# A mixture kernel's expert stage: row choice moved from GpSimd to VectorE, merging of weights in two halves

### Which function is being tuned?

```python
def peer(x, w_q, sub_keys, expert_u, expert_v):
    ...
    q = (xt @ w_q).reshape(T, P_HEADS, 2, P_HALF)
    s = jnp.einsum('thcd,ckd->thck', q, sub_keys).astype(jnp.float32)
    v1, i1 = lax.top_k(s[:, :, 0], P_TOPK)
    v2, i2 = lax.top_k(s[:, :, 1], P_TOPK)
    cand = (v1[..., :, None] + v2[..., None, :]).reshape(T, P_HEADS, P_TOPK * P_TOPK)
    best, pos = lax.top_k(cand, P_TOPK)
    e_idx = (jnp.take_along_axis(i1, pos // P_TOPK, axis=-1) * P_KEYS
             + jnp.take_along_axis(i2, pos % P_TOPK, axis=-1))
    g = jax.nn.softmax(best, axis=-1)
    ...
        u = expert_u[eb]
        act = jax.nn.gelu(jnp.einsum('thkd,td->thk', u, xb).astype(jnp.float32), approximate=False)
        return jnp.einsum('thk,thkd->td', (gb * act).astype(xb.dtype), expert_v[eb])
    ...
```

### What was edited?

`choose` becomes a VectorE function, in three operations, called behind dots 4, 5, 8 and 9 of a pass; GpSimd only waits for its result. `weights` works on eight of the sixteen dots at a time: the first half behind dot 7, the second behind dot 15, and for pass 0 behind the routing of pass 1. Merging, turning and the value matmuls go in two halves with it, and ScalarE's gelu and copies likewise.

```diff
-            def choose(a, k):
-
-                at = slice(k, k + 4)
-                pool.wait_ge(counted, TOP * a + k + 4)
-                pool.tensor_scalar(last[:, a, at], copies[:, a, at], 1.0, None, ALU.is_equal).then_inc(v_chosen, 1)
-                pool.wait_ge(v_chosen, TOP * a // 2 + k // 2 + 1)
-                pool.tensor_scalar(away[:, a, at], last[:, a, at], -float(EXPERTS), float(EXPERTS), ALU.mult, ALU.add
-                                   ).then_inc(v_chosen, 1)
-                pool.wait_ge(v_chosen, TOP * a // 2 + k // 2 + 2)
-                pool.tensor_tensor(vidx[:, a, at], away[:, a, at], eidx[:, a, at], ALU.add).then_inc(v_ready, 1)
-                pool.wait_ge(v_ready, TOP * a // 4 + k // 4 + 1)
...
-                    choose(a, k)
+                    pool.wait_ge(v_ready, (TOP * a + k) // 4 + 1)
...
+            def gelu(a, h):
+
+                half = slice(8 * h, 8 * h + 8)
+                act.wait_ge(dot_done, TOP * a + 8 * h + 8)
+                act.activation(act_g[:, a, half], act_u[:, a, half], ACT.Gelu, scale=rs2).then_inc(gelu_done, 1)
+
+            def spread_out(a, h):
+
+                act.wait_ge(v_ready, 4 * a + 2 * h + 2)
+                for g in range(2 * h, 2 * h + 2):
+                    act.wait_ge(merge_mm, 4 * a + g + 1)
+                    act.activation(merged[:, g * BLK:(g + 1) * BLK], PS[0:PARTS * OWN, 4 + g, :], ACT.Copy
+                                   ).then_inc(merge_sb, 1)
+                for g in range(2 * h, 2 * h + 2):
+                    act.wait_ge(merge_turned, 4 * a + g + 1)
+                    for k in range(4 * g, 4 * g + 4):
+                        act.activation(spread[:, a, k, :], PS[:, 4 + g, (k % 4) * OWN:(k % 4 + 1) * OWN], ACT.Copy,
+                                       scale=last[:, a, k:k + 1]).then_inc(spread_done, 1)
...
-                for k in range(TOP):
-                    act.wait_ge(same_set, (2 * TOP - 1) * a + min(2 * k + 2, 2 * TOP - 1))
-                    rows_k = same[:, MASK_AT[k]:MASK_AT[k + 1]]
-                    act.activation(rows_k, rows_k, ACT.Copy, accum_out=copies[:, a, k:k + 1]).then_inc(counted, 1)
-                act.wait_ge(dot_done, TOP * (a + 1))
-                act.activation(act_g[:, a, :], act_u[:, a, :], ACT.Gelu, scale=rs2).then_inc(gelu_done, 1)
-                for g in range(5):
-                    if g < 4:
-                        act.wait_ge(merge_mm, 4 * a + g + 1)
-                        act.activation(merged[:, g * BLK:(g + 1) * BLK], PS[0:PARTS * OWN, 4 + g, :], ACT.Copy
-                                       ).then_inc(merge_sb, 1)
-                    if g == 0:
-                        act.wait_ge(v_chosen, TOP * (a + 1) // 2)
-                        continue
-                    act.wait_ge(merge_turned, 4 * a + g)
-                    for k in range(4 * g - 4, 4 * g):
-                        act.activation(spread[:, a, k, :], PS[:, 3 + g, (k % 4) * OWN:(k % 4 + 1) * OWN], ACT.Copy,
-                                       scale=last[:, a, k:k + 1]).then_inc(spread_done, 1)
+                for h in range(2):
+                    for k in range(8 * h, 8 * h + 8):
+                        act.wait_ge(same_set, (2 * TOP - 1) * a + min(2 * k + 2, 2 * TOP - 1))
+                        rows_k = same[:, MASK_AT[k]:MASK_AT[k + 1]]
+                        act.activation(rows_k, rows_k, ACT.Copy, accum_out=copies[:, a, k:k + 1]).then_inc(counted, 1)
+                    if h == 0:
+                        gelu(a, 0)
+                spread_out(a, 0)
+                gelu(a, 1)
+                spread_out(a, 1)
...
-                if g == 0:
-                    pe.wait_ge(parts_set, a + 1)
-                    pe.wait_ge(counted, TOP * (a + 1))
+                if g % 2 == 0:
+                    pe.wait_ge(parts_set, 2 * a + g // 2 + 1)
+                    pe.wait_ge(counted, TOP * a + 4 * g + 8)
...
-                merge(a, 0)
-                merge(a, 1)
-                turn_merged(a, 0)
-                merge(a, 2)
-                turn_merged(a, 1)
-                values(a, 0)
-                merge(a, 3)
-                turn_merged(a, 2)
-                values(a, 1)
-                turn_merged(a, 3)
+                for g in (0, 2):
+                    merge(a, g)
+                    merge(a, g + 1)
+                    turn_merged(a, g)
+                    turn_merged(a, g + 1)
+                    values(a, g)
+                    values(a, g + 1)
                 if a + 1 < QUADS:
                     name_columns(a + 1)
-                values(a, 2)
-                values(a, 3)
...
-            def weights(a):
-
-                dve.wait_ge(best_exp, a + 1)
-                step(dve.reciprocal(gsum[:, a, 1:2], gsum[:, a, 0:1]))
-                dve.wait_ge(gelu_done, a + 1)
-                step(dve.scalar_tensor_tensor(gate[:, a, 1, :], gate[:, a, 0, :], gsum[:, a, 1:2], act_g[:, a, :],
-                                              ALU.mult, ALU.mult))
-                left = gate[:, a, 1, :]
+            def weights(a, h):
+
+                half = slice(8 * h, 8 * h + 8)
+                if h == 0:
+                    dve.wait_ge(best_exp, a + 1)
+                    step(dve.reciprocal(gsum[:, a, 1:2], gsum[:, a, 0:1]))
+                dve.wait_ge(gelu_done, 2 * a + h + 1)
+                step(dve.scalar_tensor_tensor(gate[:, a, 1, half], gate[:, a, 0, half], gsum[:, a, 1:2],
+                                              act_g[:, a, half], ALU.mult, ALU.mult))
+                left = gate[:, a, 1, half]
                 for c in range(PARTS):
-                    step(dve.tensor_copy(piece[:, :, c], left))
+                    step(dve.tensor_copy(piece[:, half, c], left))
                     if c + 1 < PARTS:
-                        step(dve.tensor_tensor(rest[:, c, :], left, piece[:, :, c], ALU.subtract))
-                        left = rest[:, c, :]
+                        step(dve.tensor_tensor(rest[:, c, half], left, piece[:, half, c], ALU.subtract))
+                        left = rest[:, c, half]
                 if a:
                     dve.wait_ge(merge_mm, 4 * a)
-                dve.tensor_tensor(parts[:].rearrange("p k (c t) -> p (k c) t", c=PARTS),
-                                  piece[:].rearrange("p k c -> p (k c)").unsqueeze(2).to_broadcast([P, TOP * PARTS, OWN]),
-                                  diag.unsqueeze(1).to_broadcast([P, TOP * PARTS, OWN]), ALU.mult).then_inc(parts_set, 1)
+                dve.tensor_tensor(parts[:, half].rearrange("p k (c t) -> p (k c) t", c=PARTS),
+                                  piece[:, half].rearrange("p k c -> p (k c)").unsqueeze(2)
+                                  .to_broadcast([P, 8 * PARTS, OWN]),
+                                  diag.unsqueeze(1).to_broadcast([P, 8 * PARTS, OWN]), ALU.mult).then_inc(parts_set, 1)
+
+            def choose(a, g):
+
+                at = slice(4 * g, 4 * g + 4)
+                dve.wait_ge(counted, TOP * a + 4 * g + 4)
+                dve.tensor_scalar(last[:, a, at], copies[:, a, at], 1.0, None, ALU.is_equal)
+                step(dve.tensor_scalar(away[:, a, at], copies[:, a, at], 1.0, float(EXPERTS), ALU.is_gt, ALU.mult))
+                dve.tensor_tensor(vidx[:, a, at], away[:, a, at], name[:, a, at], ALU.add).then_inc(v_ready, 1)
...
                     dot(2 * TOP * a + n)
+                    if n in (4, 5, 8, 9):
+                        choose(a, (4, 5, 8, 9).index(n))
+                    if n == 7:
+                        weights(a, 0)
                     if n in (3, 7):
                         for k in range(2 * n - 6, 2 * n + 2):
                             later_copies(a, k)
-                weights(a)
 
             quad(0)
             routing(1)
+            weights(0, 1)
             quad(1)
+            weights(1, 1)
```

More of the change, by code:

```diff
@@ L208, in block_program @@
             last = sb(late, "last", [P, QUADS, TOP])
-            away = sb(late, "away", [P, QUADS, TOP], U32)
+            away = sb(late, "away", [P, QUADS, TOP])
             upto = sb(late, "upto", [P, P])
@@ L295, in block_program @@
         upto_set, named, name_rows, names_sb = sem("upto_set"), sem("named"), sem("name_rows"), sem("names_sb")
-        same_set, counted, v_chosen, v_ready, x2_added = (
-            sem("same_set"), sem("counted"), sem("v_chosen"), sem("v_ready"), sem("x2_added"))
+        same_set, counted, v_ready, x2_added = sem("same_set"), sem("counted"), sem("v_ready"), sem("x2_added")
         parts_set, merge_mm, merge_sb, merge_turned = (
```

### What does the profiler show before the change?

One profiled execution on the slowest core, in us unless ns is written; L12 is line 12 of the kernel. 1 busy time (PEld: TensorE's weight loads), 2 busy tenths in 40 slices (PEclk: granted clock), 3 DMA queues, 4 the chain that ended last, 5 costly groups with the idle time before them and its releaser, 6 DMA issues.

```text
span 722.8 us, 8059 instructions; the slowest of 8 cores (710.9 to 722.8 us)
## 1 busy us (share of the span) xinstructions
PE 539.0 (75%) x2684; PEld 363.4 (50%) x2684; DVE 584.0 (81%) x795; ACT 464.3 (64%) x659; POOL 135.7 (19%) x106
## 2 busy tenths in 40 slices
PE   0889899999888989998869888988585009700196
PEld 0767688878656666687845444434243005300051
DVE  2899798897999999898779888888789995199800
ACT  2777977786879888887677767777556702245020
POOL 1000000010010000000000000000076886548830
PEclk9999999999999999999788989999679558955588
DMA  8999999999999999999999999999899959999993
GB/s 251 343 308 333 341 345 345 325 337 347 342 336 346 343 339 348 344 331 338 342 342 340 342 332 344 342 340 341 293 318 343 338 199 300 344 342 344 324 326 155
DMA packets 33816, 235.55 MB, mean 326 GB/s; under 512 B 4719, under 2 KB 4991, under 8 KB 5207
## 3 DMA queue, kind: packets, MB, share of 16 engines
q1 hardware_dynamic: 24352, 174.75, 70.8%
q0 software_dynamic: 9424, 60.30, 24.7%
HBM read 242.16 MB, written 0.26 MB: 335 GB/s over the span
## 4 chain that ended last, share of the span: by engine, by line
PE 33%; DVE 31%; DMA 24%; issue 7%; ACT 5%; SPq 0%; POOL 0%; DVEq 0%; POOLq 0%; ACTq 0%
DMA raw<-in_units 16%; DVE wlo L1083 12%; PE PS L759 4%; PE PS L760 4%; DVE raw L1426 4%; PE PS L769 4%; PE PS L770 3%; DMA raw<-in_expert_u,eidx 3%; DVE same L1460 3%; DMA raw<-in_expert_v,vidx 3%; ACT whi L468 3%; PE PS L1021 2%; DVE gx L1426 2%; PE PS L814 2%; PE PS L754 2%
## 5 line engine op out<-in xcount | busy, mean ns | idle before, releaser
L1083 DVE TENSOR_TENSOR wlo<-raw,whi 128x1024 fp32r<-128x1024 f32 x328 | 389.7, 1233 | 40.5 <-ACT whi L468 26.4
L468 ACT ACTIVATE whi<-raw 128x1024 fp32r<-128x1024 f32 x328 | 333.8, 1053 | 103.8 <-DMA raw<-in_units 39.7
L759 PE MATMUL PS<-whi,xt 128*128 128x512 f32 x288 | 120.7, 419 | 10.8 <-DVE wlo L1083 10.5
L760 PE MATMUL PS<-wlo,xt 128*128 128x512 f32 x288 | 114.2, 396 | 0.0
L1021 PE MATMUL PS<-same,parts 128*96 128x512 bf16 (+1 forms) x80 | 21.2, 431 | 99.8 <-DVE parts L1444 99.8
L759 PEld LDWEIGHTS PS<-whi,xt 128*128 128x128 f32 x288 | 54.8, 190 | 31.7 <-DVE wlo L1083 14.5
L1021 PEld LDWEIGHTS PS<-same,parts 128*96 128x96 bf16 x80 | 11.5, 153 | 111.7 <-DVE parts L1444 101.7
L769 PE MATMUL PS<-whi,heads_t 128*64 128x512 f32 x128 | 57.4, 448 | 4.7 <-DVE wlo L1083 4.6
L760 PEld LDWEIGHTS PS<-wlo,xt 128*128 128x128 f32 x288 | 54.8, 190 | 8.8
L711 ACT ACTIVATE same<-same 128x2048 bf16<-128x2048 bf16 (+15 forms) x32 | 35.0, 1096 | 31.4 <-DVE same L1460 31.4
L770 PE MATMUL PS<-wlo,heads_t 128*64 128x512 f32 x128 | 53.7, 419 | 0.0
(11 more groups left out here) (279 smaller groups left out, 869.6 us busy)
## 6 DMA issues: line engine op xcount, KB each, us to landing
raw<-in_units SPq DMA_DIRECT2D x164, 1024.0 KB, 13.8
xs<-in_x_seq SPq DMA_DIRECT2D x2, 1024.0 KB, 9.5
x<-in_x_own POOLq DMA_DIRECT2D x1, 256.0 KB, 7.6
raw<-in_expert_v,vidx POOLq DMA_INDIRECT x16, 15.9
out<-out_sb SPq DMA_DIRECT2D x1, 256.0 KB, 2.0
raw<-in_expert_u,eidx POOLq DMA_INDIRECT x15, 21.6
const<-in_consts SPq DMA_DIRECT2D x1, 200.0 KB, 12.1
const<-in_consts SPq DMA_DIRECT2D x1, 176.0 KB, 8.4
```

Of the source, the lines that this page charges most:

```text
L468: act.activation(whi[:, u % HI, :], raw[:, n % RAW, (u % 2) * HW:(u % 2 + 1) * HW], ACT.Copy).then_inc(hi_made, 1)
L759: pe.matmul(PS[:, b % 2, :], x, vh, start=first, stop=False)
L760: mm = pe.matmul(PS[:, b % 2, :], x, vl, start=False, stop=last)
L1083: dve.tensor_tensor(wlo[:, u % LO, :], raw[:, n % RAW, (u % 2) * HW:(u % 2 + 1) * HW], whi[:, u % HI, :].bitcast(F32), ALU.subtract).then_ ...
```

### How fast was the old version?

| | |
|---|---|
| time, median of 3 | 721.75 us |
| profiled execution, its time | 724.5 us |
| its span, slowest core (5) | 722.8 us |
| spans of the eight cores | 710.9 to 722.8 us |
| granted TensorE clock, share of full | 0.878 to 0.895 |
| busy: PE, DVE, ACT, POOL | 75%, 81%, 64%, 19% |
| GpSimd gathers (queue q0) | 60.30 MB |
| chain that ended last | PE 33%, DVE 31%, DMA 24% |

### Faster or slower?

The kernel now needs 0.56% less time.

The kernel after takes 719.0 us (median of 11 runs), the kernel before 723.78 us (median of 11 runs of the same sessions). The ratio is 0.9944 with a 95% interval of 0.9926 to 0.9963: faster by 0.56%, or 723.78 x 0.0056 = 4.1 us, where 7.2 us were forecast. The two medians as they stand differ by 4.8 us. The ratios here, and the medians by core, leave out executions in which the cores of a die ran at a lower clock together (2 of these 11 of the kernel after, 1 of the 7 of the kernel with the choice alone on VectorE, and 3 of 18 of the kernel before).

A forecast was written before the change was run, and what follows sets the result against it. The prediction took expert-row transfers to bound the kernel from 560 us to the end. It summed 721.75 - 7.2 (closed hole) + 0 (added VectorE work) = 714.5 us, 8 in 10 between 710.5 and 719.0 us.

The forecast's parts named there:

- The mechanism: Pass 0, 580 to 592 us: GpSimd's row choosing opens a hole in the transfers; moving it off GpSimd closes it.
- the stretch of 696 to 700 us: Near the kernel's end: DMA share near 1.00 even with gaps in TensorE and VectorE, cited as showing the transfer bound.
- the size of the hole: Pass 0, 580 to 592 us: DMA shares 0.62, 0.01 and 0.58 lose 7.2 us of transfer time, all regained.
- the tail after the drained queue: Drained queue to kernel end, with the last gather's 19.35 us: stays about as it is.
- Early merging: Values 0 to 7 merged early: a pass's last two value gathers are issued sooner, with transfers still queued; no separate time.
- The extra VectorE work: Before the second eight dots: four choices of about 0.5 us, half the weights about 3 us; backlog covers it, counted 0.
- The way to the other side: Pass 1 expert_u gathers outwait the backlog: new hole plus VectorE's 5 us, 725 us; slower by over 0.3% given 0.05.

### Why was the prediction right about the way and too large in the amount?

**The mechanism held.** The forecast said that the kernel is bound by expert-row transfers from 560 us on, that GpSimd makes a hole in them at 580 to 592 us by choosing rows in three operations of about 2 us beside a busy VectorE, and that the change closes it. The mean DMA share of the eight cores over 576 to 600 us went from 0.76 to 0.99. With the choice put back on GpSimd and all else left changed, the hole came back (shares of 0.35, 0.17 and 0.68 in 584 to 596 us on core 5) and the kernel took 723.0 us, a ratio of 1.0015 (0.9996 to 1.0034) to the kernel before. So the main cause of the measured gain of 0.56% is that VectorE does the choice: 0.4 us of three small operations between two dots, where GpSimd needed 5.6 us on core 5 before. Without it there is no gain. By itself it gave a ratio of 0.9972 (0.9935 to 1.0008), as a second hole opened, which the merging in halves closes.

The forecast gave the stretch of 696 to 700 us as one in which TensorE has gaps. The row does not show that: TensorE is busy there for 4.00 of 4.00 us, and only VectorE is idle. Other rows of the same core bear the reading out, as at 652 to 660 us, where TensorE did nothing and the DMA share was 1.00.

The Trainium skill, SBUF — State Buffer, section "SBUF: two separate sides", says that a VectorE operation with two SBUF inputs and a GpSimd operation that reads SBUF exclude each other on a shared port pair for a whole instruction. The traces agree: the last of the three, 128x4, took 2.13 us beside dots of 2.28 us, and 0.20 us in the kernel before at 595 us beside short VectorE operations.

**The step that failed is the size of the hole.** The forecast took 7.2 us from core 5, the slowest core of one profiled execution, and subtracted it whole from the time of the kernel. In the same execution the eight cores were idle for 5.9 us in the mean over 576 to 600 us, and for 0.4 us after the change: 5.5 us closed. The kernel's time is that of core 0 in 13 of 15 executions before and 7 of 9 after, and core 0's hole was 4.7 us. Core 0's median span fell by 3.9 us (721.1 to 717.2 us), the kernel by 4.1 us. Core 0 is mostly the slowest because the data give it the most rows: 62.54 MB of gathers against 60.30 MB on core 5. With every row fetched on every core, the median spans of the cores, 707.4 to 717.2 us in the kernel after, closed up to 729.1 to 732.0 us, and core 0 lost its place. What core 5's hole has beyond core 0's is worth nothing in an execution in which core 5 ends before core 0. The forecast of 714.5 us was also counted from 721.75 us, the median of three executions, where 11 gave 723.78 us; what compares is the change, 4.1 us of 7.2.

**A second term was missing.** The forecast kept the tail after the drained queue as it was. It grew: the distance between the last DMA engine and the mean of all went from 4.4 to 6.3 us in the mean of the cores, and from 4.8 to 7.1 us on core 0. In the mean this closes the account: 5.5 us of idle time closed over 576 to 600 us, less 1.9 us of tail, is 3.6 us, and the spans of the two profiled executions fell by 3.7 us on average, the median spans by 4.1 us. The same two terms account, within 0.7 us, for the mean spans of three more kernels that fetch the same rows: the choice alone on VectorE, the halves alone, and the changed kernel with a wait put into pass 0. On core 0 alone it does not close: 4.7 less 2.3 is 2.4 us, where its median span fell by 3.9 us, and the remaining 1.5 us stay open.

With the wait put into pass 0, which holds GpSimd until the first four value gathers have landed, core 0 was idle for 8.9 us more, its median span rose by 7.5 us, and the engines ended 1.9 us closer there. Fetching every row brought the mean distance from 6.3 to 3.7 us. So part of the tail comes of the skipped rows, uneven over the engines; that a hole lets the engines start level again is the reading that fits these numbers, of 1 to 2 us, and it was not isolated further. The Trainium skill, DMA: Bandwidth & Descriptors, section "The descriptor swizzle", says that in a 1 MiB transfer to 128 partitions each of the 16 engines serves eight fixed partitions; no trace here shows the engine of a packet.

**Early merging gave what was said of it, but not more time.** The forecast had the last value gather issued sooner. On core 5 it went from 698.13 to 684.04 us and took 28.14 instead of 19.35 us to land; on core 0 it went from 690.54 to 683.91 us and took 30.57 instead of 23.02 us. What the halves are good for is another thing: with the choice alone on VectorE and the merge whole, GpSimd waited 14.22 us for used values on core 0 and 6.0 us of transfers were lost there at 604 to 616 us (3.9 us in the mean of the cores over 600 to 620 us). That kernel took 719.7 us, a ratio of 0.9972 (0.9935 to 1.0008); whether the halves make the kernel faster than that stays open, as the interval includes 0.9944.

**The extra VectorE work was hidden, as forecast.** Four choices cost 4 x 0.35 us and the first half of the weights 2.8 us (566.34 to 569.12 us on core 0), 4.2 us where 5 us were forecast. The DMA share stayed at 0.98 to 1.00 on all cores at 600 to 620 us, behind the later merge of values 8 to 15. The way to the other side, a new hole there and 725 us, did not come: the gathers of pass 1 did wait 9.44 us for used values on core 0, at 616.02 us, and the backlog covered it.

### What carries over to other kernels?

Before a hole is subtracted from a time, look at it on every core, and ask which core sets the time over many executions; the slowest of one profiled execution can be another, and data-dependent traffic can single one out. A small operation in the path that issues transfers costs what its engine's neighbour makes of it: move it to the engine that is between two long operations. When one wait in a queue of issues is removed, follow the issues to the next wait, since the backlog that covered it is then shorter.

### What did the runs show of the hardware?

- Three GpSimd operations on 128x4 elements took 1.8, 2.1 and 2.1 us beside VectorE dots of 2.28 us, with the choice put back on GpSimd in the changed kernel, and 0.25, 0.19 and 0.20 us at 594 to 595 us of the kernel before beside short VectorE operations.
- A gather issue on GpSimd mostly took 1.9 to 2.6 us beside dots, and 0.94 to 0.99 us without. One took 6.69 us (553.20 us, core 0 of the kernel after), beside the back-to-back operations on `same` and a dot.
- After a long stretch of saturated gathers the 16 DMA engines end 3.7 us apart (last against mean, mean of eight cores) even when every gather fetches all of its 128 rows, and 6.3 us when rows are skipped. On core 5 of the kernel after, the share of 0.06 at 708 to 712 us is one engine of 16 at work.
